# PEER mixers written as straight programs, with the selection two blocks ahead and the next block's first-table rows fetched ahead of the second table's

**Profile.** How to read it: one execution, slowest core, us unless ns; L and a number is a source line. 1 busy time by engine, 2 the same in 40 slices (tenths; PEclk the granted TensorE clock), 3 DMA queues, 4 the chain that set the end, 5 groups by cost and what they waited for, 6 DMA issues and landing times.

```text
span 3036.6 us, 25633 instructions
## 1 busy us (share of the span) xinstructions
PE 2173.9 (72%) x6324; PEld 1062.8 (35%) x6324; DVE 1632.5 (54%) x3913; ACT 503.5 (17%) x1291; POOL 1649.1 (54%) x1543
## 2 busy tenths in 40 slices
PE   6998766766677666665899967584858584767666
PEld 2545322332333232322356643232323232323223
DVE  3254564656565565556423455656565656555654
ACT  2432111111111111111250121011111110111111
POOL 0002676666676677667400035766677667567663
PEclk9998887988788888887999978887878787888888
DMA  9992999899989899989722138899899898989995
GB/s 304 311 296 98 354 345 347 292 351 343 360 332 337 311 345 393 340 314 347 264 74 81 59 149 334 329 356 339 333 346 355 322 337 321 338 309 355 328 359 219
DMA packets 326341, 912.92 MB, mean 301 GB/s; under 512 B 31952, under 2 KB 128464, under 8 KB 325744
## 3 DMA queue, kind: packets, MB, share of 16 engines
q0 software_dynamic: 221184, 805.40, 71.2%
q1 hardware_dynamic: 97840, 101.20, 10.3%
q10 hardware_dynamic: 7232, 5.39, 0.6%
HBM read 909.26 MB, written 2.63 MB: 300 GB/s over the span
## 4 chain that ended last, share of the span: by engine, by line
issue 30%; PE 21%; DVE 15%; DMA 12%; POOL 10%; another core or an unknown queue 7%; DVEq 3%; ACT 1%; POOLq 1%; SPq 0%; ACTq 0%
POOL arena L326 9%; DMA arena<-in_peer_u,idx 9%; PE psum L727 7%; PE psum L670 7%; DVE arena L1086 2%; DMA slab<-in_ada_w 2%; DVEq L89 2%; POOL arena L332 1%; PE psum L635 1%; PE psum L849 1%; DVEq L227 1%; DVE small L1052 1%; DVE e L1056 1%; DVE i12u L1034 1%
## 5 line engine op out<-in xcount | busy, mean ns | idle before, releaser
L727 PE MATMUL psum<-arena,diag 128*128 128x512 f32 x3072 | 1465.8, 640 | 777.8 <-issue 547.0
L326 POOL DMA_INDIRECT arena<-in_peer_u,idx x768 | 873.1, 1137 | 1079.9 <-DVE idx L1057 551.7
L1086 DVE SCALAR_TENSOR_TENSOR arena<-arena,xtok 128x1024 f32<-128x1024 f32 x768 | 940.8, 1226 | 559.0 <-DMA arena<-in_peer_u,idx 511.7
L727 PEld LDWEIGHTS psum<-arena,diag 128*128 128x128 f32 x3072 | 624.6, 206 | 1606.8 <-issue 1412.7
L332 POOL DMA_INDIRECT arena<-in_peer_v,idx x768 | 772.0, 1005 | 269.7 <-issue 230.1
L467 ACT ACTIVATE diag<-ident,wts 128x128 f32<-128x128 f32 x768 | 260.8, 393 | 824.2 <-PE psum L727 368.9
L670 PE MATMUL psum<-arena,slab 128*128 128x384 f32 x672 | 226.1, 494 | 7.0 <-DVE arena L1169 4.8
L670 PEld LDWEIGHTS psum<-arena,slab 128*128 128x128 f32 x672 | 127.4, 192 | 100.2 <-issue 11.0
L708 PE MATMUL psum<-area 128*128 128x384 f32 (+1 forms) x512 | 162.1, 475 | 0.0
L461 ACT ACTIVATE tanh<-inner 128x16 f32<-128x16 f32 (+2 forms) x52 | 11.1, 213 | 705.4 <-DVE inner L1093 494.6
L708 PEld LDWEIGHTS psum<-area 128*128 128x128 f32 x512 | 97.9, 191 | 65.0 <-issue 8.4
(11 more groups left out here) (205 smaller groups left out, 1375.0 us busy)
## 6 DMA issues: line engine op xcount, KB each, us to landing
slab<-in_ada_w SPq DMA_DIRECT2D x33, 1024.0 KB, 9.7
area<-in_peer_wq SPq DMA_DIRECT2D x16, 1024.0 KB
arena<-in_peer_u,idx POOLq DMA_INDIRECT x768
arena<-in_peer_v,idx POOLq DMA_INDIRECT x768
slab<-in_gla_w_in SPq DMA_DIRECT2D x12, 1024.0 KB, 5.7
keys<-in_ada_w SPq DMA_DIRECT2D x8, 1024.0 KB, 9.1
area<-in_ada_w SPq DMA_DIRECT2D x7, 1024.0 KB, 7.7
slab<-in_rg_w_in SPq DMA_DIRECT2D x5, 1024.0 KB, 11.8
```

What stands on the lines that cost most here:

```text
L326: pool.indirect_dma_start(ubuf[j % US], None, u_rows, bass.IndirectOffsetOnAxis(ap=idx[t][:, j:j + 1], axis=0)).then_inc(u_in[j % US], 16)
L727: mm = pe.matmul(acc[t][:, half * 512:(half + 1) * 512], diag[j % DS][:, :], vbuf[j][:, half * 512:(half + 1) * 512], start=False, stop=Tr ...
L1086: dve.scalar_tensor_tensor(ubuf[j % US], ubuf[j % US], 1.0, xtok[:, t * D:(t + 1) * D], ALU.mult, ALU.mult, accum_out=dots[t][:, j:j + 1]) ...
```

**Old kernel.**

- time, median of 3: 3046.56 us (3038.17 to 3049.81)
- the profiled execution: 3038.44 us, span 3036.6 us
- TensorE / VectorE / GpSimd / ScalarE busy: 2173.9 / 1632.5 / 1649.1 / 503.5 us
- bytes of the gathers' queue: 805.40 MB of 912.92 MB
- mean rate over the span: 301 GB/s

**Computes.**

```python
def peer(xm, wq, k1, k2, u_tab, v_tab):          # 16384 rows of 1024 in each table
    q = (xt @ wq).reshape(T, 8, 2, 128)           # 8 heads
    s1 = jnp.einsum('thd,hnd->thn', q[:, :, 0], k1)
    s2 = jnp.einsum('thd,hnd->thn', q[:, :, 1], k2)   # 128 keys each
    v1, i1 = lax.top_k(s1, 16)
    v2, i2 = lax.top_k(s2, 16)
    cand = (v1[..., :, None] + v2[..., None, :]).reshape(T, 8, -1)
    cid = (i1[..., :, None] * 128 + i2[..., None, :]).reshape(T, 8, -1)
    sc, pos = lax.top_k(cand, 16)
    eid = jnp.take_along_axis(cid, pos, axis=-1)
    gate = jax.nn.softmax(sc, axis=-1)
    ...
        ub = jnp.take(u_tab, eb, axis=0)
        act = jax.nn.gelu(jnp.einsum('td,thkd->thk', xb, ub))
        vb = jnp.take(v_tab, eb, axis=0)
        return jnp.einsum('thk,thkd->td', gb * act, vb)
```

**Change tried.** All heads are written out and the loops go, with the increments that stood after each wait in them. Selection is made for block b+2 while block b is worked on: the top 16 of both score rows before the weights of b, the rest after them; the two halves are interleaved, and indices, scores' exponentials and sums are kept in four buffers by turns. Scores have two buffers by turns, one for each head. GpSimd issues the u gathers of block b and then the v gathers of block b-1, and buffers are taken by a running number. TensorE makes the queries of the next head ahead of the first block's products and its scores in the middle of them. A small weight (`wz`) of the GLA mixer now lies in the selection's work tile and is loaded at the end of the first mixer. Longer stretches of removed lines are cut from the diff; they stand in the kernel before.

```diff
@@ -38,6 +38,7 @@
 US, VS, DS = 8, 16, 8
 LAST_PARTS = (range(0, 8), range(8, 12), range(12, 16))
 NSTEP = NB - 1 + len(LAST_PARTS)
+AHEAD = 2
 RG_C = 8.0
 GELU_C = 0.7978845608028654
@@ -81,23 +82,18 @@
 
 
     def __init__(self, eng, sem):
-        self.eng, self.sem, self.base, self.n = eng, sem, 0, 0
-
-    def __call__(self, ins, apart=None):
+        self.eng, self.sem, self.n = eng, sem, 0
+
+    def mark(self, ins):
         self.n += 1
         ins.then_inc(self.sem, 1)
...
+        return self.n
+
+    def need(self, n):
+        self.eng.wait_ge(self.sem, n)
+
+    def __call__(self, ins):
+        self.need(self.mark(ins))
 
 
@@ -181,11 +176,14 @@
         ubuf = [arena[:, i * D:(i + 1) * D] for i in range(US)]
         vbuf = [arena[:, (US + i) * D:(US + i + 1) * D] for i in range(VS)]
         hP = cols(area)
-        score_sb = area[:, C * T:C * T + NT * 2 * NK].rearrange("p (t n k) -> p t n k", t=NT, n=2)
+        score_sb = [[area[:, o:o + NT * NK].rearrange("p (t k) -> p t k", t=NT) for o in (C * T, C * T + NT * NK)],
+                    [arena[:, 24 * D:24 * D + NT * NK].rearrange("p (t k) -> p t k", t=NT), sb("score1", [P, NT, NK])]]
         wq_slab = area[:, 3840:3840 + C * SW].rearrange("p (c n) -> p c n", c=C)
         qT = [area[:, 5888 + i * T:5888 + (i + 1) * T] for i in range(2)]
         diag = [sb(f"diag{i}", [P, P]) for i in range(DS)]
         work = sb("work", [P, 2 * NK])
+        wz = work[:, :].rearrange("p (c n) -> p c n", c=C)
+        flag = sb("flag", [P, 1])
         cand, cand2 = sd[:, 0:TOPK * TOPK], rstd[:, 0:TOPK * TOPK]
         v12 = sb("v12", [P, 2, TOPK])
@@ -310,32 +303,37 @@
                 u_rows = peer_u.rearrange("l n d -> (l n) d")
                 v_rows = peer_v.rearrange("l n d -> (l n) d")
                 pool.wait_ge(sem("h_ready"), 32 * (layer + 1))
...
+                def up(b, part):
+                    for j in part:
+                        n = (layer * NB + b) * TOPK + j
+                        if n >= US:
+                            pool.wait_ge(u_free, n - US + 1)
+                        pool.indirect_dma_start(
+                            ubuf[n % US], None, u_rows,
+                            bass.IndirectOffsetOnAxis(ap=idx[b % 4][:, j:j + 1], axis=0)).then_inc(u_in[n % US], 16)
+
+                def down(b, part):
+                    for j in part:
+                        n = (layer * NB + b) * TOPK + j
+                        if n >= VS:
+                            pool.wait_ge(v_free, n - VS + 1)
+                        pool.indirect_dma_start(
+                            vbuf[n % VS], None, v_rows,
+                            bass.IndirectOffsetOnAxis(ap=idx[b % 4][:, j:j + 1], axis=0)).then_inc(v_in[n % VS], 16)
+
+                for b in range(NB):
+                    pool.wait_ge(sem("idx_ready"), layer * NB + b + 1)
+                    if b < NB - 1:
+                        up(b, range(TOPK))
+                        if b >= 1:
+                            down(b - 1, range(TOPK))
+                    else:
+                        up(b, LAST_PARTS[0])
+                        down(b - 1, range(TOPK))
+                        down(b, LAST_PARTS[0])
+                        for part in LAST_PARTS[1:]:
+                            up(b, part)
+                            down(b, part)
 
             gathers(0)
@@ -426,59 +422,35 @@
                 query(1)
                 for half in range(2):
                     act.wait_ge(sem("first_s_mm"), 2 * layer + half + 1)
-                    act.activation(score_sb[:, 0, half, :], bank[6 + half][:, 0:NK], ACT.Copy
+                    act.activation(score_sb[0][half][:, 0, :], bank[6 + half][:, 0:NK], ACT.Copy
                                    ).then_inc(sem("first_s_ev"), 1)
                 sample(range(2, C))
 
             def peer(layer):
 
-                ib, vr = layer * NB, layer * (VS + NB * TOPK)
-
                 def queries(h, t0=0):
                     for half in range(2):
-                        act.wait_ge(sem("q_mm"), h * 2 + (2 * PH * layer + half + 1))
+                        act.wait_ge(sem("q_mm"), 2 * (PH * layer + h) + half + 1)
                         act.activation(qT[half][:, t0 * P:T], bank[6 + half][:, t0 * P:T], ACT.Copy
                                        ).then_inc(sem("q_ev"), 1)
 
                 def scores(h, t0=0):
 
+                    if h >= 2:
+                        act.wait_ge(sem("idx_ready"), layer * NB + (h - 1) * NT)
...
+                def exps(b):
+                    act.wait_ge(sem("idx_ready"), layer * NB + b + 1)
+                    act.activation(ex[b % 4][:, :], sc[b % 4][:, :], ACT.Exp, bias=nmax[b % 4][:, 0:1],
+                                   accum_out=esum[b % 4][:, 0:1]).then_inc(sem("exp_ready"), 1)
 
                 def total(t):
-                    act.wait_ge(v_free, vr + VS + (NB - NT + t + 1) * TOPK)
+                    act.wait_ge(v_free, (layer * NB + NB - NT + t + 1) * TOPK)
                     act.activation(xtok[:, t * D:(t + 1) * D], acc[t], ACT.Copy).then_inc(sem("acc_ev"), 1)
 
                 for g in range(6):
@@ -487,11 +459,33 @@
                                    ).then_inc(sem("xt_ev"), 1)
                 queries(0, 1)
                 scores(0, 1)
-                act.wait_ge(sem("idx_ready"), ib + 1)
                 exps(0)
-                with act.Fori(0, PH - 1) as h:
-                    head(h)
-                head(PH - 1, last=True)
+                exps(1)
+                for b in range(NB):
+                    h, t = divmod(b, NT)
+                    if t == 0 and h + 1 < PH:
+                        queries(h + 1)
+                    for i, part in enumerate(parts(b)):
+                        p = slice(part[0], part[-1] + 1)
+                        act.wait_ge(sem("inner_ready"), layer * NSTEP + b + i + 1)
+                        act.activation(tanh[t][:, p], inner[t][:, p], ACT.Tanh, scale=GELU_C
+                                       ).then_inc(sem("tanh_ready"), 1)
+                        act.wait_ge(sem("w_ready"), layer * NSTEP + b + i + 1)
+                        for j in part:
+                            n = (layer * NB + b) * TOPK + j
+                            if j == 8 and t == 0 and h + 1 < PH:
+                                scores(h + 1)
+                            if n >= DS:
+                                act.wait_ge(v_free, n - DS + 1)
+                            act.activation(diag[j % DS][:, :], ident[:, :], ACT.Copy,
+                                           scale=wts[t][:, j:j + 1]).then_inc(sem("diag_ready"), 1)
+                    if b + AHEAD < NB:
+                        exps(b + AHEAD)
+                    if layer == 0 and b == NB - 1:
+                        act.dma_start(wz, gla_w_in[0].rearrange("(c p) n -> p c n", p=P)[:, :, 3 * D:3 * D + 2 * RANK]
+                                      ).then_inc(sem("wz_in"), 16)
+                    if h == PH - 1 and t >= 1:
+                        total(t - 1)
                 total(NT - 1)
 
@@ -701,8 +695,8 @@
                                   start=True, stop=True).then_inc(sem("first_s_mm"), 1)
 
                 def queries(h, t0=0):
-                    pe.wait_ge(wq_in, h * 16 + 16 * (PH * layer + 1))
-                    pe.wait_ge(sem("s_ev"), h * 2 + 2 * PH * layer)
+                    pe.wait_ge(wq_in, 16 * (PH * layer + h + 1))
+                    pe.wait_ge(sem("s_ev"), 2 * (PH * layer + h))
                     for half in range(2):
                         for c in range(C):
@@ -711,27 +705,12 @@
 
                 def scores(h, t0=0):
                     for half in range(2):
-                        pe.wait_ge(sem("q_ev"), h * 2 + (2 * PH * layer + half + 1))
+                        pe.wait_ge(sem("q_ev"), 2 * (PH * layer + h) + half + 1)
+                        o = (2 * h + half) * NK
                         for t in range(t0, NT):
                             mm = pe.matmul(bank[6 + half][:, t * P:(t + 1) * P], qT[half][:, t * P:(t + 1) * P],
-                                           keys[:, bass.ds(h * (2 * NK) + half * NK, NK)], start=True, stop=True)
+                                           keys[:, o:o + NK], start=True, stop=True)
                         mm.then_inc(sem("s_mm"), 1)
...
 
                 pe.wait_ge(keys_in, 16 * (layer + 1))
@@ -745,9 +724,21 @@
                     for half in range(2):
                         pe.matmul(acc[t][:, half * 512:(half + 1) * 512], zrow[0:1, :],
                                   zrow[0:1, 0:1].to_broadcast([1, 512]), start=True, stop=True, skip_group_check=True)
-                with pe.Fori(0, PH - 1) as h:
-                    head(h)
-                head(PH - 1, last=True)
+                for b in range(NB):
+                    h, t = divmod(b, NT)
+                    if t == 0 and h + 1 < PH:
+                        queries(h + 1)
+                    for j in range(TOPK):
```

(90 more changed lines are left out.)

**Estimate beforehand.** Gathers set the pace and transfers bind next: removing 258 us of index waits gives about 2790 us, winning 193 us at full DMA share about 2853. It expected between the two: 2815 us, range 2720 to 2930.

**Effect.** New time over old: 1.1416, so slower.

The kernel after takes 3475.73 us (3447.90 to 3498.82 over 10 runs), against 3045.62 us for the kernel before in the same comparison: a ratio of 1.1416, with a 95% interval of 1.1376 to 1.1456. It is slower by 430 us. The span of its profiled execution is 3480.6 us.

The account below looks back on a forecast made before the run.

Parts of the forecast that it names:

- the gathers did set the pace: In the mixers, 1.57 us per gather; the 1536 gathers of 48 blocks take about 2414 us of the span.
- the wait for indices was a real hole: GpSimd waits 112.1 us for indices in 1050 us; in 836 to 844 us the DMA share falls to 0.45 and 0.15.
- the next block's u rows ahead of the waiting v rows: In GpSimd's gather order, the change puts next u rows before waiting v rows; no cost was given.
- only the transfers were to bind: In the mixers, transfers bind next after index waits, their share already 0.91 to 0.94; this gives about 2853 us.
- under the transfers: VectorE's selection time stays but moves under the transfers; VectorE is busy about 0.59 of the stretch.
- The wait of the eight u buffers for VectorE: In the mixers, the ring of eight u buffers still waits for VectorE; a reason for landing between 2790 and 2853 us.
- the loading of the straight programs' code: Code loads through gather-filled queues could stall GpSimd 8 us per block, giving about 3170 us; slower had chance 0.08.
- 258 us of index waits: In the mixers, all GpSimd index waits gone, 112.1 x 1536/668 = 258 us, which gives about 2790 us.
- 193 us by the idle DMA share: In the mixers, full DMA share at today's efficiency wins 8% of 2414, 193 us, which gives about 2853 us.

**Why the prediction was wrong.**

It said 2815 us, and the kernel took 3475.73 us instead of 3045.62.

**The main cause.** The change fetches the v rows of block b-1 after the u rows of block b, while ScalarE's program still finishes all work of b-1 ahead of the tanh of b: eight scaled diagonals, whose buffers come free only by products of those v rows, and copies of queries and scores that TensorE makes behind the same products. So tanh and scores come late. In 1050 us of the first mixer VectorE stands 362.4 us ahead of the weights, in single waits of up to 40.2 us, and 141.2 us for scores; the eight u buffers stay full, GpSimd stands 273.3 us for them, and the DMA share is 0.75 to 0.77 where it was 0.91 to 0.94. With the tanh put ahead of that work, TensorE's scores put ahead of the products and the new gather order kept, the kernel took 3055.57 us, 420 of the 430 us less; with only queries and scores moved, 3206.05 us. With the gather order alone undone it took 2983.91 us. So it takes both, the new order of gathers and the old order of ScalarE's and TensorE's work.

**What held.** In the kernel before, the gathers did set the pace, and the wait for indices was a real hole. GpSimd waited 112.1 us for indices in 410 to 1460 us before, and no such wait is left after.

**The step that failed.** The prediction put the next block's u rows ahead of the waiting v rows and gave this no price: with the index waits gone, only the transfers were to bind. It took an index that is ready early as a gather that can run, and moved VectorE's selection "under the transfers" with all else as it was. The wait of the eight u buffers for VectorE was named without a term of its own in the sum; it measured 273.3 us in 1050, where it was 7.8 us before. The prediction never followed tanh through ScalarE's order, and did not see that the selection, now ahead of the weights, needs scores from behind the same products. In the kernel before, the v rows of a block were asked for ahead of the next block's u rows, so that order hid the dependence; the change put 16 u gathers between them. The Trainium skill's page "PSUM — Partial Sum Buffer" (Engine vs sequencer instructions) says that the queues of ScalarE and VectorE are strict FIFO; the trace agrees, since a tanh whose input was ready at 719.69 us ran at 751.72, behind copies and diagonals of the block before.

**The way to slower that it named** was the loading of the straight programs' code, at about 3170 us. It was not that: a kernel with the same straight programs and the gathers in the old order took 2983.91 us, and in every kernel the queues that carry instructions use 0.1% of the DMA engines' time or less.

**The size of the gain was wrong as well.** The prediction counted 258 us of index waits, and 193 us by the idle DMA share. With the stall taken out by undoing the gather order, the gain was 62 us by the medians (3046.13 to 2983.91). Most of the index wait was not won but traded: in that run GpSimd waited 133.3 us in the same 1050 us for buffers, 82.0 of them ahead of v gathers and 51.3 ahead of u gathers, where it had waited 112.1 us for indices and some 20 us for buffers. The DMA share rose only to 0.93 to 0.94. The prediction priced the transfers as the next limit, but not the buffers that GpSimd would wait for next.

**What to carry to other kernels.**

Before a transfer is put ahead of another, follow the delayed one through every in-order engine that uses it, and see what of the next block stands behind that use; a small ring (eight diagonals here) makes such a wait out of work that looks independent. A wait taken from an engine is worth only the distance to its next wait: look at the free buffers behind it and at who frees them. Where one engine's tiny instructions show idle time that is a large part of the span (here 904.9 us ahead of the 52 that join tanh and gate into the weights), look for their input in the program of the engine that makes it, and read what stands ahead of it there.

**What the runs showed of the hardware.**

In some stretches in which the DMA engines ran at 410 GB/s, products of TensorE were seen well after their shown end by the engines that waited for them. In the kernel with only the gather order undone, TensorE's twelve score matmuls are shown at 778.96 to 780.46 us, and the copies that wait for them came at 802.08 and 809.76; TensorE itself then waited for the next diagonal:

```profile
778.96 1.50 PE L703 MATMUL psum<-keys,area 128*128 128x128 f32 x12
810.68 19.65 PE L730 MATMUL psum<-arena,diag 128*128 128x512 f32 x42 [30.22 <-ACT diag L472]
...
802.08 0.49 ACT L435 ACTIVATE area<-psum 128x384 f32<-128x384 f32 x1 [35.03 <-remote]
809.76 0.49 ACT L435 ACTIVATE area<-psum 128x384 f32<-128x384 f32 x1 [7.18 <-remote]
```

The windows of this stretch show a DMA share of 1.03 until 808 us, and the second copy came as it fell:

```profile
792.00:796.00 4.00, 0.00 (x0) 0.00 (x0) 3.86 (x7) 0.00 (x0) 3.09 (x4) 0.50 1.03 410
804.00:808.00 4.00, 0.00 (x0) 0.00 (x0) 1.59 (x8) 0.00 (x0) 2.02 (x3) 0.50 1.03 410
808.00:812.00 4.00, 1.32 (x2) 0.83 (x3) 1.65 (x12) 2.24 (x8) 0.00 (x0) 0.50 0.75 299
```

The kernel after has it too: scores shown as done at 736.34 us and copied at 748.01, as the share fell from 1.03 to 0.48; in all five heads whose scores fall in 410 to 1460 us the last copy came 10 to 13 us after the shown end. A high share alone does not bring it. In the kernel before, scores shown as done at 1161.06 us were copied by 1161.10, at a share of 1.04 and 394 to 395 GB/s for 8 us before and 12 us after. With the queries and scores alone moved, the last copies followed within 0.04 us in all six heads of that stretch; there the share was 0.59 to 0.78 in the 8 us before.

Whether the products themselves or their signals were late is open, as no run separates them. The Trainium skill's page "Perfetto Trace Analysis" (Tensor Engine Instruction (MATMUL, LD_WEIGHTS)) says that the profiler computes a matmul's end from the size of the instruction and a delay of SBUF. The gap of 21.6 us between a shown end and its copy would fit an end that is not measured, but a late signal would fit it as well.

This is not the main cause of the slower time, since the kernel without late copies still took 3206.05 us, 160 us over the kernel before. But it is part of the tanh's delay: of the 32 us from 719.69 to 751.72, 11.7 lie between the shown end of the scores and their copy. Some 11 us at each of the 14 heads whose scores are made inside the mixers would be about 155 us, an estimate from these gaps that takes all of them to lie on the way to the end; no run took the late copies away and left the rest. They may also be why the mixers don't hold the peak rate, as v buffers are freed by these products; that was not tested.
